# A two-layer decoder trunk on eight cores: the pooling stage in another order, weight sums ahead of the first splits, the last head's scores behind a mix

## The edit

- SP: x_edge, edge_m and small are loaded right behind tile 0; cols and pw_raw behind tile 1. POOL's queue: pool_scale_b is loaded once x_edge has landed, and the two norm gains once the first half of pw_raw has, ahead of the low parts of the pool weights instead of behind them.
- PE: edges and mix(1) ahead of project(0); the loop counter is m. From tile 2 on project(t) waits for norm_y of tile t-2 instead of the add. Transposes of tile m-3 stand at the end of step m; the begins stand one step earlier.
- ACT: edge root, root of tile 1, the edge copy and pool_high(1) ahead of the pool weights' high parts; in the loop take_transposes ahead of norm_x.
- DVE: pool_low(0), the edges and scale_table(1) ahead of the pool weights; the loop is norm_y(m-2), take_transposes(m-5), pool_low(m), scale_table(m+2), split_w, norm_h(m-3).
- POOL: all four combine_tokens stand behind the last add.
- ACT and DVE: the weight sums of pair 2 and their splits stand ahead of split_w(2). T1 to T4 are split behind classic_tap(1,0) and split_w(4). silu(1), classic_tap(1,1) on ACT and classic_taps(1,1), make_hidden(1) on DVE stand behind w22 in the body of pair 2.
- Layer two: the scores of head 3 stand behind mix 3 and its gate, not behind gate 5; on DVE the rotation of its keys stands behind gate 3, the low scores of heads 1, 2, 3 behind scores 2, mix 1, mix 5.

```diff
@@ -47,13 +47,13 @@
...
         steps.append(("gate", j))
-        if j == 5:
-            steps.append(("scores", 3))
     gates = iter(range(EARLY_GATES, VT))
...
             steps.append(("gate", next(gates)))
+        if n == 3:
+            steps.append(("scores", HEADS - 1))
     steps.append(("own_x", 0))
@@ -620,16 +620,16 @@
...
                 if t == 0:
+                    last_rows = x.rearrange("(t s) c -> t s c", s=P)[:, P - WMAX:, :]
+                    sp.dma_start(x_edge[:, :], last_rows).then_inc(edge_in, 16)
+                    sp.dma_start(edge_m[:, :], edge_tables).then_inc(edge_table_in, 16)
+                    sp.dma_start(small[:, :], small_tables).then_inc(small_in, 16)
+                if t == 1:
                     sp.dma_start(cols[:, :], columns).then_inc(cols_in, 16)
...
                         sp.dma_start(pw_raw[:, part, :], maps[:, part, :]).then_inc(pw_in[n], 16)
-                        if n == 0:
-                            last_rows = x.rearrange("(t s) c -> t s c", s=P)[:, P - WMAX:, :]
-                            sp.dma_start(x_edge[:, :], last_rows).then_inc(edge_in, 16)
-                    sp.dma_start(small[:, :], small_tables).then_inc(small_in, 16)
-                    sp.dma_start(edge_m[:, :], edge_tables).then_inc(edge_table_in, 16)
             def load_hidden(n):
@@ -657,7 +657,11 @@
...
+            pool.wait_ge(edge_in, 16)
             pool.dma_start(pool_scale_b[:, :], row(pool_scale)).then_inc(scale_in, 16)
+            pool.wait_ge(pw_in[0], 16)
+            pool.dma_start(gain_post[:, :], row(norm_gain[0, 1])).then_inc(gain_in, 16)
+            pool.dma_start(gain_pre[:, :], row(norm_gain[0, 2])).then_inc(gain_in, 16)
@@ -671,8 +675,6 @@
...
                 tt(pw_lo[:, ks, :], pw_raw[:, ks, :], f32(pw_hi[:, ks, :]), ALU.subtract).then_inc(pw_split, 1)
-            pool.dma_start(gain_post[:, :], row(norm_gain[0, 1])).then_inc(gain_in, 16)
-            pool.dma_start(gain_pre[:, :], row(norm_gain[0, 2])).then_inc(gain_in, 16)
@@ -700,12 +702,10 @@
...
                 pool.dma_start(x_scr[t], x_p[:, t, :]).then_inc(x_stored[t // TH], 16)
-                if t == TT - 2:
-                    pool.wait_ge(mix_scaled, TH)
-                    pool.wait_ge(edge_mixed, 1)
-                    pool.wait_ge(pw_scaled, G)
-                    combine_tokens(TH)
-            for t in range(TH + 1, TT):
+            pool.wait_ge(mix_scaled, TH)
+            pool.wait_ge(edge_mixed, 1)
+            pool.wait_ge(pw_scaled, G)
+            for t in range(TH, TT):
                 combine_tokens(t)
@@ -936,7 +936,7 @@
...
                 if t >= 2:
-                    pe.wait_ge(x1_done, t - 1)
+                    pe.wait_ge(yn_done, t - 1)
                 dst = pair(2 + 4 * (t % 2))
@@ -956,23 +956,24 @@
...
             keep_busy(SECOND_IDLE, 5)
-            pool_project(0)
             pe.wait_ge(small_in, 16)
             mix_edges()
-            for step in range(2, TT + 4):
-                if step - 1 < TT:
-                    pool_mix(step - 1)
-                if 1 <= step - 2 < TT:
-                    pool_project(step - 2)
-                if step == TT + 1:
+            pool_mix(1)
+            pool_project(0)
+            for m in range(1, TT + 3):
+                if m + 1 < TT:
+                    pool_mix(m + 1)
+                if m < TT:
+                    pool_project(m)
+                if m == TT:
                     begin(0, 0, 0, 0)
-                if step == TT + 2:
                     begin(0, 0, 0, 1)
-                if step == TT + 3:
+                if m == TT + 1:
                     pe.wait_ge(yn_done, TT - 1)
                     begin(0, 0, 1, 0)
+                if m == TT + 2:
                     begin(0, 0, 1, 1)
-                t = step - 4
+                t = m - 3
                 if 0 <= t < TT:
@@ -1352,35 +1353,34 @@
...
             pool_high(0)
+            act.wait_ge(edge_in, 16)
+            pool_root(x_edge[:, :], stat[:, 1, 6:8], edge_root)
+            first_root(1)
+            act.wait_ge(edge_mixed, 1)
+            run(edge[:, :, :].rearrange("p (b k) n -> p b (k n)", b=2), edge_psum, ACT.Copy).then_inc(edge_done, 1)
+            pool_high(1)
             for g in range(G):
...
                 run(pw_hi[:, ks, :], pw_raw[:, ks, :], ACT.Copy).then_inc(pw_hi_done, 1)
-                if g == 1:
-                    act.wait_ge(edge_in, 16)
-                    pool_root(x_edge[:, :], stat[:, 1, 6:8], edge_root)
-            first_root(1)
             first_root(2)
-            act.wait_ge(edge_mixed, 1)
-            run(edge[:, :, :].rearrange("p (b k) n -> p b (k n)", b=2), edge_psum, ACT.Copy).then_inc(edge_done, 1)
-            for t in range(1, TT + 4):
-                u = t - 1
-                if 1 <= u < TT:
-                    pool_high(u)
-                if 0 <= t - TT + 1 < 2:
-                    split_w(t - TT + 1)
-                if 2 < t + 1 < TT:
-                    first_root(t + 1)
-                u = t - 2
+            for m in range(1, TT + 4):
+                if 1 < m < TT:
+                    pool_high(m)
+                if 0 <= m - TT + 1 < 2:
+                    split_w(m - TT + 1)
+                if m + 2 < TT:
+                    first_root(m + 2)
+                u = m - 1
                 if 0 <= u < TT:
...
                     root(u, pair(2 + 4 * (u % 2)), 0, y_root)
-                u = t - 3
+                u = m - 4
+                if 0 <= u < TT:
+                    take_transposes(u, 4)
+                u = m - 2
                 if 0 <= u < TT:
                     norm_x(u, x_p[:, u, :])
-                u = t - 4
-                if 0 <= u < TT:
-                    take_transposes(u, 4)
@@ -1406,28 +1406,25 @@
...
+            high_sums(CLASSIC)
+            high_sum1(CLASSIC)
             split_w(2)
...
             silu(0)
+            classic_tap(1, 0)
+            split_w(2 * CLASSIC)
             act.wait_ge(pool_done, TT)
...
             high_tokens(T3)
-            classic_tap(1, 0)
-            split_w(2 * CLASSIC)
-            high_sums(CLASSIC)
-            silu(1)
             high_tokens(T1)
-            high_sum1(CLASSIC)
             high_tokens(T4)
...
             for i in range(CLASSIC, FT):
-                if i == CLASSIC:
-                    classic_tap(1, 1)
                 act.wait_ge(slice_done, 2 * i)
@@ -1448,6 +1445,9 @@
...
+                if i == CLASSIC:
+                    silu(1)
+                    classic_tap(1, 1)
                 if i + 1 < FT:
@@ -1707,6 +1707,14 @@
...
             scale_table(0)
+            pool_low(0)
+
+            dve.wait_ge(edge_root, 1)
+            chain.mark(dve.reciprocal(stat[:, 2, 6:7], stat[:, 1, 7:8]))
+            chain.wait()
+            dve.wait_ge(edge_table_in, 16)
+            dve.tensor_scalar(edge_mix[:, :], edge_m[:, :], stat[:, 2, 6:7], None, ALU.mult).then_inc(edge_scaled, 1)
+            scale_table(1)
@@ -1717,35 +1725,29 @@
...
                 if g == 1:
-                    pool_low(0)
-
-            dve.wait_ge(edge_root, 1)
-            chain.mark(dve.reciprocal(stat[:, 2, 6:7], stat[:, 1, 7:8]))
-            chain.wait()
-            dve.wait_ge(edge_table_in, 16)
-            dve.tensor_scalar(edge_mix[:, :], edge_m[:, :], stat[:, 2, 6:7], None, ALU.mult).then_inc(edge_scaled, 1)
-            scale_table(1)
-            for t in range(1, TT + 4):
-                u = t - 1
-                if 1 <= u < TT:
-                    pool_low(u)
-                if 0 <= t - TT + 1 < 2:
-                    split_w(t - TT + 1)
-                if t + 1 < TT:
-                    scale_table(t + 1)
-                u = t - 2
+                    pool_low(1)
+            scale_table(2)
+
+            for m in range(1, TT + 5):
+                u = m - 2
                 if 0 <= u < TT:
...
                     norm_y(u, pair(2 + 4 * (u % 2)), y_stp[:, u % 4, :])
-                u = t - 3
+                u = m - 5
+                if 0 <= u < TT:
+                    take_transposes(u, 4)
+                if 1 < m < TT:
+                    pool_low(m)
+                if m + 2 < TT:
+                    scale_table(m + 2)
+                if 0 <= m - TT + 1 < 2:
+                    split_w(m - TT + 1)
+                u = m - 3
                 if 0 <= u < TT:
                     norm_h(u, x_p[:, u, :], y_stp[:, u % 4, :])
-                u = t - 4
-                if 0 <= u < TT:
-                    take_transposes(u, 4)
@@ -1807,27 +1809,24 @@
...
+            subtract_weights(CLASSIC)
+            sum_weights(CLASSIC)
+            low_sums(CLASSIC)
+            low_sum1(CLASSIC)
             split_w(2)
...
             make_hidden(0)
+            classic_taps(1, 0)
+            split_w(2 * CLASSIC)
             low_tokens(T2, 1)
             low_tokens(T3, 2)
-            classic_taps(1, 0)
-            split_w(2 * CLASSIC)
-            subtract_weights(CLASSIC)
```

(19 more changed lines are left out.)

## The program it belongs to

```
for layer in (0, 1):
    h = rms_norm(x, g0)
    m = pool_mixer(h)      # layer 0: mean of the last 2/4/8/16 tokens - token, then a 256x256 map per group, * scale
      | retention(h)       # layer 1: q, k (4 heads, rotary), v, gate; decayed causal scores; group norm; silu(gate) * o; w_out
    x = x + rms_norm(m, g1)
    h = rms_norm(x, g2)
    f = (silu(gate) * val) @ w_down    # gate, val: h @ w_up (5632 columns), causal depthwise convolution of width 3
    x = x + rms_norm(f, g3)
```

## Baseline

| | |
|---|---|
| three runs, us | 1306.24, 1171.05, 1172.13; median 1172.13 |
| profiled execution, us | 1172.54 |
| its span, slowest core (core 5) | 1170.7 |
| spans of the eight cores | 1165.0 to 1170.7 |
| granted TensorE clock | 0.981 to 0.988 |
| busy, share of the span | PE 96%, PEld 84%, DVE 60%, ACT 39%, POOL 23% |
| chain that ended last | PE 80%, DVE 9%, DMA 4%, issue 3%, ACT 2% |

### Profiler output for the unedited kernel

The page is one execution under the profiler, slowest core; times in us unless marked ns, Lnnn a source line. Parts: engine busy times, 40 slices in busy tenths (PEclk is TensorE's granted clock), DMA queues, the critical chain, the costliest instruction groups (busy, mean ns, idle before and its releaser), DMA issues.

```text
span 1170.7 us, 15713 instructions; the slowest of 8 cores (1165.0 to 1170.7 us)
## 1 busy us (share of the span) xinstructions
PE 1120.9 (96%) x6384; PEld 983.8 (84%) x6384; DVE 700.0 (60%) x827; ACT 461.9 (39%) x680; POOL 271.3 (23%) x263
## 2 busy tenths in 40 slices
PE   5887999999999999998999999999999999999997
PEld 5876878888888888887888888889888999999995
DVE  2894898888889898873333563374255301524357
ACT  3761634343534444442232552272114211123355
POOL 2339214234152422001000120040004100301244
PEclk7998999999999999998999999999999899999999
DMA  8720222322222313238344466452338515988891
GB/s 214 253 109 18 72 95 73 104 72 90 86 97 75 113 58 114 81 109 247 129 153 136 148 216 212 151 180 92 108 108 266 196 63 174 337 279 265 292 297 65
DMA packets 52672, 174.05 MB, mean 149 GB/s; under 512 B 5880, under 2 KB 7288, under 8 KB 52600
## 3 DMA queue, kind: packets, MB, share of 16 engines
q1 hardware_dynamic: 41944, 134.73, 35.6%
q0 software_dynamic: 10656, 38.31, 9.3%
HBM read 150.48 MB, written 22.54 MB: 148 GB/s over the span
## 4 chain that ended last, share of the span: by engine, by line
PE 80%; DVE 9%; DMA 4%; issue 3%; ACT 2%; POOL 2%; SPq 0%; DVEq 0%; POOLq 0%; ACTq 0%
PE ps L867 21%; PE ps L869 21%; PE ps L868 21%; PE ps L1127 15%; DMA pw_raw<-in_pool_w 1%; DVE y_stp L1675 1%; DMA g_f<-g_scratch 1%; DMA h_f<-h_scratch 1%; DVE w_lo L1657 1%; DVE a_lo L1687 1%; DVE y_stp L1670 1%; PE ps L1169 1%; DVE conv L1756 1%; PE ps L903 1%; DVE a_lo L1706 1%
## 5 line engine op out<-in xcount | busy, mean ns | idle before, releaser
L1657 DVE TENSOR_TENSOR w_lo<-w_raw,w_hi 128x1024 fp32r<-128x1024 f32 x76 | 96.0, 1263 | 173.3 <-ACT w_hi L1314 173.3
L1314 ACT ACTIVATE w_hi<-w_raw 128x1024 fp32r<-128x1024 f32 x76 | 80.4, 1058 | 196.2 <-PE ps L869 160.5
L867 PE MATMUL ps<-a_hi,w_hi 128*128 128x512 f32 (+1 forms) x416 | 149.9, 360 | 1.5 <-DVE a_lo L1687 1.3
L868 PE MATMUL ps<-a_lo,w_hi 128*128 128x512 f32 (+1 forms) x416 | 148.5, 357 | 0.0
L869 PE MATMUL ps<-a_hi,w_lo 128*128 128x512 f32 (+1 forms) x416 | 148.5, 357 | 0.0
L867 PE MATMUL ps<-w_hi,gs_hi 128*128 128x512 f32 x352 | 138.5, 393 | 3.7 <-DVE gs_lo L1661 3.7
L868 PE MATMUL ps<-w_lo,gs_hi 128*128 128x512 f32 x352 | 138.1, 392 | 0.0
L869 PE MATMUL ps<-w_hi,gs_lo 128*128 128x512 f32 x352 | 138.0, 392 | 0.0
L1756 DVE SCALAR_TENSOR_TENSOR conv<-u_t,cols,conv 128x1023 f32<-128x1023 f32 x80 | 105.6, 1320 | 19.3 <-ACT conv L1388 17.8
L867 PE MATMUL ps<-t_hi,sum_hi 128*128 128x512 f32 x240 | 93.4, 389 | 0.0
L868 PE MATMUL ps<-t_lo,sum_hi 128*128 128x512 f32 x240 | 93.4, 389 | 0.0
(11 more groups left out here) (274 smaller groups left out, 2407.7 us busy)
## 6 DMA issues: line engine op xcount, KB each, us to landing
w_raw<-in_weights SPq DMA_DIRECT2D x138, 512.0 KB, 3.8
raw_more<-in_weights SPq DMA_DIRECT2D x48, 512.0 KB, 6.6
w_own<-in_weights SPq DMA_DIRECT2D x32, 512.0 KB, 4.8
g_scratch<-conv POOLq DMA_DIRECT2D x22, 512.0 KB, 3.7
g_f<-g_scratch SPq DMA_DIRECT2D x44, 256.0 KB, 3.9
x_p<-in_x SPq DMA_DIRECT2D x8, 512.0 KB, 6.3
x_scratch<-x_p POOLq DMA_DIRECT2D x8, 512.0 KB, 3.1
x_st<-x_scratch POOLq DMA_DIRECT2D x8, 512.0 KB, 11.1
```

The lines of the kernel that those rows point to most:

```text
L867: mm(dst, lhs[0], rhs[0], start=start, stop=False, skip_group_check=more)
L868: mm(dst, lhs[0], rhs[1], start=False, stop=False, skip_group_check=more)
L1314: run(split_of(s)[0], raw_of(s), ACT.Copy).then_inc(w_hi_done, 1)
L1657: tt(lo, raw_of(s), f32(hi), ALU.subtract).then_inc(split_dve, 1)
```

## Measured

Change in run time: -0.96%.

The changed kernel takes 1160.55 us (median of 4 runs, 1159.78 to 1161.71), the kernel before 1172.32 beside it (1172.13 without its run of 1306.24). The ratio is 0.9904, its 95% interval 0.9885 to 0.9923: 11.3 us or 1% faster, less than the 2% that one measurement can tell for sure and more than its interval. The profiled execution took 1161.71 us, its slowest core 7 spans 1159.9 where core 5 of before spanned 1170.7: 10.8 us less.

The account below looks back on a forecast made before the run. PE bounds it from 163 to 525 us, DVE the pooling stage. Terms -8.1 - 7.2 - 7.1 + 9 + 1.6 - 0.3 - 1.0 + 1.3 = -11.8 against 1172.54 us: 1160.5 us forecast, range 1147 to 1171.

Parts of the forecast that it names:

- The start: 0 to 52 us: edges and mix(1) fill PE's idle wait for pool weights; project(3) ends at 43.9, -8.1 us.
- The second rival: Start bound by transfers, not order: tiles land as late as before, first term 0, time 1168.5 us; chance 0.12.
- The cadence: Tiles 3 to 7: norm_h no longer waits for POOL's add, a tile takes 6.5 us; -7.2 us.
- The tail: To the end of slices 0 and 1: no combine before the last add, 30.2 us for 37.3; -7.1 us.
- The weight sums: Before slice 2: moved sums collide with POOL's combines and delay w_lo; +9 us, plus 1.6 at the lower clock.
- I give it four turns a combine: Weight sums: DVE gets four operations in per 11 us combine, so seven operations take 17.5 us.
- The lower bound of this term: Weight sums: cost 0 if no turn is lost, with w_lo ready at 92.7 us.
- The first rival: The sums slip in free, PE does not wait at slice 2, time 1150 us; chance 0.23.
- The classic slices: classic_taps(1,1) and make_hidden(1) behind w22_lo: 1.6 us of PE idle go, next wait is 0.6; -1.0 us.
- The last head's scores: Near 905 us: a wait for gate 4's Silu replaces that for k_rot and ends later; +1.3 us.
- The third rival: DVE loses every turn until the combines end at 112: w_lo at 117, time 1170 us; chance 0.09.
- the fourth: Slower than before: fuller start keeps TensorE's clock at the lower level, time 1200 us; chance 0.04.

Follow-up runs that it names:

- the first experiment: The changed kernel with the weight sums and their splits back behind split_w(4), so the split of slice 2 comes first: 1160.74 and 1160.77 us.

## Afterwards

### Why the prediction was right, and which of its steps were wrong

The time came out as forecast, 1160.55 for 1160.5 us, and several of its terms did not: their errors cancelled. Term by term, in profiled times (core 5 before, core 7 after):

**The start: forecast -8.1, measured -4.0** (project(3) ends at 48.0, for 43.9). The step that failed is "pool_scale_b, late by the wait for x_edge on POOL, is still ahead of the maps that it scales: nothing for both". The rows of the changed kernel, POOL then DVE:

```profile
13.23 0.72 POOL L661 DMA_DIRECT2D pool_scale_b<-in_pool_scale  x1 [12.80 <-DMA x_edge<-in_x]
17.88 0.54 POOL L663 DMA_DIRECT2D gain_post<-in_norm_gain  x1 [3.93 <-DMA pw_raw<-in_pool_w]
```

```profile
14.46 0.16 DVE L1713 RECIPROCAL stat<-stat 128x1 f32<-128x1 f32 x1 [2.18 <-ACT stat L1342]
...
23.52 1.67 DVE L1724 SCALAR_TENSOR_TENSOR pw_raw<-pw_raw,cols,pool_scale_b 128x256 f32<-128x256 f32 x4 [5.76 <-DMA pool_scale_b<-in_pool_scale]
```

x_edge was issued at 1.63 and landed at 12.9; only then was pool_scale_b issued, and it landed at 23.4, while the first weights lay there from 17.9 on. I had the cover and its failure in the text (the maps wait, the lower bound), but took the cover to hold. Project(0) ended at 32.4 and not at 27. The experiment without that wait shows that the mistake was not this queue alone: with a DMA share of 0.88 from 12 to 31 us, something else is late in the other order too. The second rival (the start is bound by transfers) holds by half.

**The cadence: forecast -7.2, measured -9.1.** The mechanism is right, and shown by putting norm_h back: the gain goes, though some of it by the wait for the root and not by the collision. The size was off: I took 6.5 us for a tile from the old period less its wait; it is 5.98, so 21.7 us for the stretch, where I had 23.6. norm_h at 1.28 us is as forecast.

**The tail: forecast -7.1, measured -6.5.** It took 30.8 us for 30.2; slices 0 and 1 end at 100.46 instead of 97.7, which is the start's lateness less the cadence's gain.

**The weight sums: forecast +9, measured +5.04.** The step that failed is "I give it four turns a combine". Here is DVE, then POOL, of the changed kernel:

```profile
92.38 1.75 DVE L1792 TENSOR_TENSOR sum_f<-w_raw 128x512 f32<-128x512 f32 x1
94.05 1.78 DVE L1798 TENSOR_TENSOR sum_f<-w_raw 128x512 f32<-128x512 f32 x1
95.86 1.67 DVE L1800 TENSOR_TENSOR sum_f<-sum_f,w_raw 128x512 f32<-128x512 f32 x1
...
103.07 2.28 DVE L1657 TENSOR_TENSOR w_lo<-w_raw,w_hi 128x1024 fp32r<-128x1024 f32 x1
```

```profile
93.66 1.62 POOL L697 TENSOR_TENSOR t_f<-a_hi,t_f 128x512 f32<-128x512 f32 x1
95.36 1.62 POOL L699 TENSOR_TENSOR t_f<-t_f,a_lo 128x512 f32<-128x512 f32 x1
96.94 1.74 POOL L690 TENSOR_TENSOR t_f<-t_f,a_lo 128x512 f32<-128x512 f32 x1
```

One DVE operation goes with each POOL operation, at every border: a sum takes 1.67 to 1.78 us (0.68 of its own and some 1.0 of waiting), POOL's 1.62 to 1.74 for 1.29. The seven operations with w_lo run from 92.38 to 105.35, 13.0 us and not 17.5. The row at 99.84 from which I took two missed borders did not stand for the rest. The rule of the Trainium skill (SBUF — State Buffer, "Who interferes with whom"), that a DVE instruction with two SBUF inputs contends with GpSimd's reads and that the shared ports are "an exclusive lock", agrees with these rows; who is first at a border is what the sum turned on. For an instruction with at most one SBUF input that section sets a condition, "outside the 2-port perf modes", which the prediction left out. DVE's `scale_table` has one SBUF tensor as its input, and beside POOL's add (36.06 to 38.45) it was slowed, 1.49 us for the 0.49 that it takes at 42.87:

```profile
37.25 1.49 DVE L1702 TENSOR_SCALAR mix<-mix_m,stat 128x512 f32<-128x512 f32 x1
```

Whether it ran in such a mode no run here shows. The lower clock behind the wait for w_lo cost 1.5 us for the 1.6 forecast (granted 0.62 from 105.5 to 109.5; 108 products in 26.19 us, and in 24.67 in the kernel with the sums behind, which has no wait there). The lower bound of this term names 92.7 us for w_lo, which its own terms don't give: 89.2 + 4.9 + 1.2 is 95.3, still ahead of 97.7, so the bound of 0 stands.

What the text did not see at all is what these 5 us were worth. The first rival (the sums are free) was priced at 10.6 us below the forecast; the first experiment made them free and the time did not move. DVE's chain to the fifth product of pair 2 ends at 140.4 to 140.9 either way. I had looked at that place, with a gap of 0.6 us, for what it costs in the forecast order, and not for how near it stands behind the wait that I was pricing. Only with both out of the way did 3.0 to 3.5 us appear.

**The classic slices: forecast -1.0, measured -1.0** (0.65 us of idle time for 1.64).

**The last head's scores: forecast +1.3.** On the profiled cores the gates of the changed kernel wait 8.0 us where k_rot cost 4.6, 3.4 more: too small by 2.1. But those are not the same core. ACT and PE of core 7:

```profile
897.16 1.06 ACT L1569 ACTIVATE h_hi<-h_f 128x1024 fp32r<-128x1024 f32 x1 [2.42 <-DMA h_f<-h_scratch]
898.12 0.26 ACT L1564 ACTIVATE gates<-ps 128x130 f32<-128x130 f32 x1
```

```profile
888.30 3.85 PE L1128 MATMUL ps<-own,w_own 128*128 128x130 f32 x32 [1.69 <-ACT gates L1564]
898.43 4.92 PE L1128 MATMUL ps<-own,w_own 128*128 128x130 f32 x21 [6.29 <-ACT gates L1564]
```

The order is the forecast one: tile 7 lands, its copy, then the Silu, then PE. The 1.69 us is the wait for tile 6, which four cores of before also had (1.76 us) and core 5 had not. From the first gate to PE's first wait for w_lo_down, some 250 us later, the eight cores take 251.4 us in the mean before, 250.8 after and 250.7 with the scores moved back (each the mean of eight differences of two starts, read from the timelines). So the move costs nothing in the mean; the slowest core of the changed kernel took 253.7, that of before 250.2.

Summed: -4.0 - 9.1 - 6.5 + 5.0 + 1.5 - 0.3 - 1.0 + 3.4 = -11.0 us, for 10.8 less span. That the forecast met the time to 0.1 us is luck: the start gave 4.1 us less than forecast and the sums cost 4.0 us less. The third rival (every turn lost) and the fourth (the clock) did not come: the granted clock is 0.73 from 12 to 31 us and 1.00 from 31 to 101 us.

### What to carry to other kernels

An operation with two SBUF inputs on DVE should stand where GpSimd pauses, and an operation that reads PSUM beside GpSimd's work: with one instruction back in its old place, a tile of the loop took 1.8 us more. One SBUF input alone was no safeguard: `scale_table` took 1.0 us more beside the add. A wait is worth what the next limit leaves of it: before pricing one, look 30 to 40 us further for the next place where PE meets the same engine's chain; if that is within a microsecond, only both edits together pay. And in this start, with a DMA share near 0.9, moving one transfer ahead moved others back.

### What the runs showed that I had not expected

- An operation of DVE with two SBUF inputs and one of POOL alternate with no border missed through 13 us (1.7 us a pair of 512 elements, DVE's 0.68 and POOL's 1.29 alone), so both lose: the sums 1.0 us each, POOL 0.3 to 1.0.
- x_edge, 512 KB in rows taken from all tiles, took 11.29 us from its issue at 1.63 until it landed; pool_scale_b, one row spread over all partitions, 10.21 us.
- The granted clock fell to the lower level (1.2 GHz) for a few microseconds after waits of PE of 4.2 to 5.0 us (0.62 after 5.04 us, 0.60 after 4.22, 0.56 after 5.01) and did not after waits of 1.17 and 1.61 us (1.00 in the windows behind both). Waits at the same place thus cost more than their length: 5.01 us of waiting was followed by 12 products in 4.92 us, 1.17 us by the same 12 in 2.98.
